# Products of ones by ones in five waits of TensorE, in a two-layer decoder step on eight cores

### What is the reference?

```python
xp = xp + op.reshape(bp, tp, A_Q_W) @ w_o_a[l]            # layer 0: window attention
...
kbp, vbp = shared_kv(xp, g_kv, w_kv_s)                    # layer 1: one shared K and V
hp = rms_norm(xp, g_attn[l])
qp = (hp @ w_q_b[b]).reshape(bp, tp, B_N_GROUPS, B_SLOTS, HEAD_DIM)
op = dilated_prompt(qp, kbp, vbp, slopes_b)
osm = dilated_sample(qs, kcb, vcb, slopes_b)
xp = xp + op.reshape(bp, tp, B_SLOTS * HEAD_DIM) @ w_o_b[b]
...
xp = xp + swiglu(rms_norm(xp, g_ffn[l]), w_gate_up[l], w_down[l])
xs = xs + swiglu(rms_norm(xs, g_ffn[l]), w_gate_up[l], w_down[l])
y_prompt = rms_norm(xp, g_final)
```

### What does the change do?

A helper issues a product of `ONES` by `ONES`, 128 columns wide, a number of times into a bank of which nothing is read before it is written anew. It is called in five places: 34 times at the start as soon as `ONES` is written, 8 times ahead of the transposes of the second attention's first unit, 8 times ahead of those of the tenth unit (with a wait for that bank's readers), 12 times ahead of the first product of the second feed-forward, which follows the third norm, and 7 times between the first and the second product of the last norm's sum.

```diff
--- before.py
+++ after.py
@@ -1747,10 +1747,16 @@
                     ins = mm(PS[:, 2 * PLAN.pair(key) + c, 0:width], ONES[:], x[:, a:a + width], start=True, stop=True)
                 return ins
 
+            def keep_warm(n, bank):
+
+                for _ in range(n):
+                    mm(PS[:, bank, 0:P], ONES[:], ONES[:], start=True, stop=True)
+
             def split_ready(n):
                 return lambda k: pe.wait_ge(S["xl"], KT * n + k + 1)
 
             pe.wait_ge(S["pad"], 2)
+            keep_warm(34, 7)
             CCH = ((NZ, LOWQ), (NZ + LOWQ, LOWQ))
 
 
@@ -2052,9 +2058,11 @@
                         ins = mm(PS[o, bank, c + P:c + 256], q(g), far, start=True, stop=True)
                 ins.then_inc(S["b_score"], 1)
 
-            def turn_b(i):
+            def turn_b(i, spare=None):
                 kind = UNITS[i][0]
                 rows, cols, kept, b0, x = scored(i)
+                if spare is not None:
+                    keep_warm(8, spare)
                 pe.wait_ge(S["b_norm"], i + 1)
                 if i:
                     pe.wait_ge(S["b_pt"], i)
@@ -2139,7 +2147,7 @@
             wait_user(pe, ("qB", 3))
             def first_turn():
                 wait_user(pe, ("qB", 4))
-                turn_b(0)
+                turn_b(0, 5)
 
             for i in range(len(UNITS) + 3):
                 if 1 <= i < len(UNITS) and i != SAMPLE + 1:
@@ -2150,7 +2158,11 @@
 
                     wait_user(pe, ("qB", 5))
                     values_b(i - 3)
-                if 3 <= i < len(UNITS) + 2:
+                if i == len(UNITS):
+
+                    pe.wait_ge(S["b_ttr"], i - 1)
+                    turn_b(i - 2, 2)
+                elif 3 <= i < len(UNITS) + 2:
                     turn_b(i - 2)
                 if i >= 3 and i - 3 != SAMPLE and i != SAMPLE + 2:
                     values_b(i - 3)
@@ -2181,6 +2193,7 @@
             for f in range(FT):
                 pair_free(("gu1", f))
                 if f == 0:
+                    keep_warm(12, 2 * PLAN.pair(("gu1", f)))
 
                     for k in range(KT):
                         pe.wait_ge(S["xbl"], KT + k + 1)
@@ -2204,6 +2217,8 @@
             pair_free(("sums", 4, 1))
             o = PS[:, 2 * PLAN.pair(("sums", 4, 1)), 0:BT]
             mm(o, ONES[:], SQSB[:], start=True, stop=False)
+            wait_user(pe, ("d1", 1))
+            keep_warm(7, 2 * PLAN.pair(("d1", 1)))
             for x in range(2):
                 pe.wait_ge(S["sq"], 5 * KT - 1 + x)
                 ins = mm(o, ONES[:], SQB[:, x, :], start=False, stop=(x == 1))
```

### What does the profiler show before the change?

One profiled execution on the slowest core, in us unless ns is written; L12 is line 12 of the kernel. 1 busy time (PEld: TensorE's weight loads), 2 busy tenths in 40 slices (PEclk: granted clock), 3 DMA queues, 4 the chain that ended last, 5 costly groups with the idle time before them and its releaser, 6 DMA issues.

```text
span 1045.2 us, 17429 instructions; the slowest of 8 cores (1032.2 to 1045.2 us)
## 1 busy us (share of the span) xinstructions
PE 1002.4 (96%) x7035; PEld 958.2 (92%) x7035; DVE 628.6 (60%) x964; ACT 457.8 (44%) x776; POOL 221.4 (21%) x198
## 2 busy tenths in 40 slices
PE   5999999999999999999999999999999898899996
PEld 5897887789999999999999999999999587899996
DVE  6376676754596863477643777444336524778763
ACT  7434545443434541155421454334226334766651
POOL 0033233201211000000000000024208422365572
PEclk9899999999989899999999999999899997899998
DMA  6710010112254522122232222224937201588760
GB/s 193 217 52 21 21 42 21 41 42 81 71 124 117 140 82 81 44 89 101 81 84 69 81 82 77 89 79 137 286 135 250 61 1 61 174 239 252 236 208 27
DMA packets 33761, 112.17 MB, mean 107 GB/s; under 512 B 4450, under 2 KB 5986, under 8 KB 33394
## 3 DMA queue, kind: packets, MB, share of 16 engines
q1 hardware_dynamic: 33298, 108.13, 34.5%
q0 software_dynamic: 384, 2.93, 0.8%
HBM read 107.42 MB, written 8.03 MB: 110 GB/s over the span
## 4 chain that ended last, share of the span: by engine, by line
PE 81%; DVE 8%; ACT 4%; issue 3%; POOL 2%; DMA 0%; DVEq 0%; SPq 0%; ACTq 0%; POOLq 0%
PE PS L1736 38%; PE PS L1916 22%; PE PS L1990 10%; PE PS L1991 5%; DVE SA L1344 3%; ACT SA L957 3%; DVE SA L1337 1%; POOL QB L800 1%; PE PS L2047 1%; ACT WH L866 1%; PE PS L2105 1%; PE PS L2069 1%; DVE PTA L1358 1%; PE PS L2051 1%; PE PS L2052 1%
## 5 line engine op out<-in xcount | busy, mean ns | idle before, releaser
L588 DVE TENSOR_TENSOR WL<-RAW,WH 128x1024 fp32r<-128x1024 f32 (+1 forms) x129 | 167.0, 1298 | 80.5 <-ACT WH L866 80.0
L866 ACT CAST WH<-RAW 128x1024 fp32r<-128x1024 f32 (+1 forms) x142 | 145.5, 1026 | 150.3 <-PE PS L1736 90.3
L1736 PE MATMUL PS<-XH,WH 128*128 128x324 f32 (+1 forms) x448 | 107.3, 322 | 11.3 <-DVE XL L1263 11.3
L1736 PE MATMUL PS<-XL,WH 128*128 128x324 f32 (+1 forms) x448 | 104.9, 317 | 0.0
L1736 PE MATMUL PS<-XH,WL 128*128 128x324 f32 (+1 forms) x448 | 104.7, 317 | 0.0
L1736 PEld LDWEIGHTS PS<-XH,WH 128*128 128x128 f32 x448 | 78.4, 200 | 19.7 <-issue 18.3
L1427 DVE TENSOR_TENSOR X<-PS,X 128x648 f32<-128x648 f32 x32 | 26.6, 833 | 92.2 <-PE PS L1736 92.2
L698 POOL COPY SQS<-SQ 128x648 f32<-128x648 f32 x2 | 1.5, 728 | 376.0 <-ACT SQ L889 376.0
L1736 PE MATMUL PS<-HH,WL 128*128 128x324 f32 x352 | 80.8, 311 | 0.0
L1736 PE MATMUL PS<-HL,WH 128*128 128x324 f32 x352 | 80.8, 311 | 0.0
L1736 PE MATMUL PS<-HH,WH 128*128 128x324 f32 x352 | 80.7, 310 | 0.0
(11 more groups left out here) (269 smaller groups left out, 2376.7 us busy)
## 6 DMA issues: line engine op xcount, KB each, us to landing
RAW<-in_w_gu SPq DMA_DIRECT2D x88, 512.0 KB, 4.5
RAW<-in_w_dn SPq DMA_DIRECT2D x32, 448.0 KB, 4.3
RAW<-in_w_dn SPq DMA_DIRECT2D x16, 512.0 KB, 4.6
RAW<-in_w_qB SPq DMA_DIRECT2D x12, 512.0 KB, 6.8
RAW<-in_w_qA SPq DMA_DIRECT2D x8, 512.0 KB, 4.5
RAW<-in_w_oA SPq DMA_DIRECT2D x8, 512.0 KB, 3.5
X<-in_xq SPq DMA_DIRECT2D x8, 324.0 KB, 8.8
XLOW<-in_xlow SPq DMA_DIRECT2D x8, 256.0 KB, 7.5
```

The costliest lines, as they stand in the source:

```text
L588: engine.tensor_tensor(lo, source(item), hi.bitcast(F32), ALU.subtract).then_inc(S[sem], 1)
L866: nc.scalar.copy(split(item)[0], source(item)).then_inc(S["wh"], 1)
L1736: ins = mm(PS[:, b + c, 0:width], w[:, k * P:(k + 1) * P], x[:, k, a:a + width], start=(k == 0 and n == 0), stop=(k == nk - 1 and n == 2))
```

### What were the times without the change?

| what | value |
|---|---|
| time, median of 3 runs | 1040.09 us (1039.36 to 1096.88) |
| profiled execution: time, span of its slowest core | 1047.0 us, 1045.2 us |
| spans of cores 0 to 3, their granted clock | 1032.2 to 1038.1 us, 0.979 to 0.989 |
| spans of cores 4 to 7, their granted clock | 1037.6 to 1045.2 us, 0.968 to 0.978 |
| core 1: TensorE busy, VectorE busy | 988.9 us (96%), 629.1 us (61%) |
| core 1, 810 to 830 us: granted clock | 0.84 in each half |
| core 1, 840 to 850 and 850 to 860 us: granted clock | 1.00 and 0.87 |
| core 1, 860 to 900 us: TensorE busy, granted clock | 34.04 of 40 us, 0.95 |
| matmuls of L1990 on core 1, mean of one | 350 ns |

### What happened to the run time?

Faster: a run takes 0.66% less time than it did.

With the fillers the kernel takes 1034.14 us (median of 6 runs) against 1039.93 us in six runs of the kernel before; the ratio on record is 0.9934, with a 95% interval of 0.992 to 0.9948 (the two medians alone give 0.9944). The forecast of 1034.5 us held, as did its range. In some executions the cores of one die run at a lower clock and end later; ratios and mean spans leave these out, medians do not, and as the profile before was taken of one, sizes are read against a second trace of the kernel before, which stands among the experiments.

The account below looks back on a forecast made before the run. The prediction took TensorE to bound the kernel, busy for 96% of core 1's span. Its savings at five places, together 5.8 us off 1040.1, led to a forecast of 1034.5 us, between 1030.5 and 1039.0.

Parts of the forecast that it names:

- That the fillers fit: In the later waits: eight fillers take 1.8 us in waits of 2.3 and 2.2 us, twelve 2.7 in 3.56.
- The fear of the slower side: Third or last norm: fillers start late as their bank frees late, delaying products; 2 to 3 us lost, giving 1042 us.
- First wait of the attention: Second attention's first wait: 0.5 us saved on the transposes, 1.1 us on the scores, perhaps 0.6 us on what follows.
- Late wait of the attention: End of the second attention: 1.1 us saved on the value products and 0.4 us on the transposes.
- Third norm: After the third norm: matmuls take 0.51 us where the mean is 0.35, for about 3.4 us; 1.5 us back.
- Last norm: At the last norm: three small products run faster, saving 0.3 us.
- The start: TensorE slow for some 4 us, but VectorE's sums and a V slab's load pace the chain: 0.3 of possible 1.2 us.

Follow-up runs that it names:

- second trace of the kernel before: The kernel before, unchanged, run and traced once more in another execution: 1041.52 us.

### Why was the prediction right, and where its sum was off?

**The main cause.** TensorE's clock falls to half at waits of the second attention and of the third norm, and the products after them take nearly twice their time; products of ones by ones in those waits keep it at full. With fillers in all five places five of eight cores showed a granted clock of 1.00 throughout from 800 to 885 us, and on one of them the twenty value products behind the attention's late wait took 1.31 us, where they took 2.40 us on a core of the kernel before. The mean span of a core fell from 1034.1 to 1027.1 us, and the time by a ratio of 0.9934 (0.992 to 0.9948); without the fillers at the start the mean core was still 5.5 us shorter than before. With the same places, order and waits, but 2, 2, 3 and 2 fillers in place of 8, 8, 12 and 7, the clock fell again after the third norm on every core and at or just ahead of the late wait on four of eight, and the ratio was 0.999 (0.9969 to 1.0011). Where it fell, the products were as slow as before the change: the first 32 of the second feed-forward took 5.9 to 7.4 us, against 5.2 us on every core with twelve fillers. Where two fillers held it at the late wait, the stage behind it took the 25.4 us that it takes with eight. So the gain is the clock's, not the order's or the bank's. The Trainium skill, in "TensorE: Matmul & The Clock Gate", part 1, says that the slow clock is the default state and that activity releases it; the trace agrees, as 1.95 us of fillers in the late wait left 1.00 where 0.50 had followed. Being busy was not always enough, though: one core of the kernel before stayed at 0.50 for 26 us with TensorE busy for 22.86 of them.

**What the prediction read: one core.** It took its sizes from one core of the first trace of the kernel before; the sizes below come from all eight cores of a second one. On the core that was read, the four later places were worth 3.2, 1.5, 0.7 and 0 us, together 5.4, against 2.2, 1.5, 1.5 and 0.3 us counted, together 5.5. It also said that this core ran at full clock except after waits, while its clock was 0.81 from 336 to 351 us without a wait; the change does not touch that stretch.

**That the fillers fit: right.** The estimate was 0.23 us for one filler of two matmuls, so 1.8 us for eight and 2.7 us for twelve; they took 2.05, 1.95 and 2.84 us on the core looked at and left 0.26 to 0.84 us of each wait. The fear of the slower side, fillers that start late and hold up the products behind them, did not come about.

**First wait of the attention: too large.** 2.2 us were counted, from a core whose clock fell there and again some 10 us later. Averaged over eight cores the stage gave 1.2 us with all places filled and 1.4 to 1.6 us with all but the start and with the attention's two places alone. The clock had not fallen at that wait on two of eight cores in the first trace of the kernel before and on one in the second, so nothing could be won on these.

**Late wait of the attention: far too small, and the step that failed.** 1.5 us were counted, from a core whose clock came back soon. The stage gave 3.7 us in the mean of eight cores: 1.4 or 1.5 us on four, as counted, and 5.4 to 6.6 us on the other four, whose clock stayed at half for 14 to 27 us. Two of these ran at half clock from about 847 to 874 us, through the end of the attention and the output projection, with TensorE busy for 22.86 of 26 us; they ended at 1039.7 and 1038.7 us, while two cores without such a stretch ended at 1030.7 and 1031.4 us. The prediction read one core and did not see them. On these two the clock fell some ten us ahead of the late wait. In the three kernels with eight fillers in both of the attention's waits (all five places, all but the start, the attention alone) no core of 24 was at half clock through the late wait, though three had about 14 us of it that ended ahead of it. The two waits were never filled apart, so which fillers prevent the long stretches stays open. The time goes by the slowest of eight, so they weigh more than the average says: with the later waits barely filled the mean core was 4.0 us shorter, but in the traced execution one core had a half-clock stretch of 26 us, and the time hardly moved.

**Third norm: a little large.** 1.5 us were counted, from products of 0.51 us that otherwise take 0.35 us, for about 3.4 us; worked out by these numbers that is 1.1 us. 1.1 us came, the same with all five places, with the two norms alone and with all but the start (0.7 us on five cores, 2.1 us at most), and between 0.1 us less and 0.3 us more in those that don't.

**Last norm: the size right where the clock falls, but it seldom fell.** 0.3 us were counted. On seven of eight cores in each trace of the kernel before, the last products took the same time as after; here on core 3, in the second trace of before and in that of after:

```profile
1031.21 1.07 PE L2209 MATMUL PS<-HFB,ONES 128*128 128x168 f32 x4 [1.91 <-DVE HFB L1703]
```

```profile
1016.56 1.73 PE L1753 MATMUL PS<-ONES 128*128 128x128 f32 x14
1018.63 1.06 PE L2224 MATMUL PS<-HFB,ONES 128*128 128x168 f32 x4 [0.35 <-DVE HFB L1703]
```

There the wait of 1.91 us ended without a loss of speed, and the seven fillers had nothing to save. On core 5 of the same trace of before the clock did fall in that wait:

```profile
1028.08 1.44 PE L2209 MATMUL PS<-HFB,ONES 128*128 128x168 f32 x4 [1.91 <-DVE HFB L1703]
```

With the attention's fillers alone these products took 1.25 to 1.49 us on all eight cores; with fillers in this wait they took 1.06 or 1.07 us on every core. So the fillers here are worth about 0.05 us in the mean against the kernel before, and some 0.4 us on a core whose clock falls.

**The start: mechanism right, size too small.** The argument was that TensorE would then wait for VectorE and for the load of a weight slab. For VectorE it does, on core 3 after:

```profile
13.50 0.51 PE L1736 MATMUL PS<-XH,WH 128*128 128x260 f32 x2 [1.23 <-DVE XL L1263]
...
34.49 0.50 PE L1736 MATMUL PS<-LH,WH 128*128 128x512 f32 x1 [0.44 <-DVE LL L1288]
37.11 0.50 PE L1736 MATMUL PS<-LH,WH 128*128 128x512 f32 x1 [0.27 <-DVE WL L588]
```

The first of these waits was 0.61 us in the second trace of before; the other two did not show there. No wait of TensorE's for the load itself shows on this core. The size was 0.3 us of a possible 1.2, from some 4 us of slow products; on the core it was read from they were slow for nearly 6 us, at 0.64 us from 11.60 to about 17.5 us. The mean core gained 1.0 us with the start's fillers alone and lost 1.5 us without them, each known to about 1 us; how much of that is the start and how much the landing of the loads, which moves a core's first norm by 1 to 2 us either way, stays open.

**The sum.** 5.8 us were forecast. The two medians differ by 5.8 us, the ratio of 0.9934 is 6.9 us, and the mean core gained 7.0 us. Three terms were too large, two too small, and the total came out close because they offset each other, which is luck. What stood firm was the mechanism: slow products after a wait, and fillers that fit into it.

### What carries over to other kernels?

Where TensorE's products run at half speed after a wait, and the wait's end is set by another engine, useless products into a free bank win the difference, if there are enough of them and they end before the wait does. Here 8 in waits of 2.3 and 2.2 us and 12 in one of 3.56 us held the clock on every core of three kernels; 2 held it on seven of eight cores in the first of these waits and on four in the second, and 3 on none in the third. Compare all cores before costing such a wait, since the time follows the core on which the clock stays down longest. Fill every wait that can drop the clock: the start alone, the attention's two waits alone and the two norms alone each gave a ratio that could not be told from 1, and with the attention's alone the stages behind the two norms, left unfilled, took 0.3 us longer each than before.

### What did the runs show of the hardware that was not expected?

- The clock can stay at half while TensorE is busy: 26 us with 22.86 us busy on core 1 in the second trace of the kernel before. Ahead of that fall there was no long wait, but short products, among them these:

```profile
844.84 1.51 PE L2079 MATMUL PS<-PTSB,VC 128*128 128x16 f32 x12
...
847.29 2.13 PE L2105 MATMUL PS<-PTB,VB 128*64 128x128 f32 x20
```

  Whether those products brought it about was not tried.
- With all five places filled the clock still falls on three of eight cores at one unfilled wait, ahead of the fourth unit's scores. On core 2 these took 2.08 us, for products that take 1.13 us on core 3, at full clock and behind the same wait:

```profile
814.89 2.08 PE L2053 MATMUL PS<-KB,QB 128*128 128x512 f32 x2 [0.78 <-DVE MIN L1613]
```

  On core 1 of the same execution the clock fell there too, and again later, with TensorE busy throughout; that core was the slowest, at 1032.5 us against 1024.1 to 1028.0:

```profile
815.00:819.00 4.00, 3.83 (x11) 2.67 (x12) 0.35 (x3) 1.94 (x3) 1.73 (x5) 0.57 0.00 0
...
840.00:852.00 12.00, 12.00 (x69) 9.73 (x66) 1.59 (x4) 1.03 (x2) 0.83 (x2) 0.50 0.01 1
```

  Filling that wait as well was not tried.
